# Decoder step in fp32 pairs: another spacing of the moving tiles, shifted weight rings, and four raw slots

**Profile.** How to read it: one execution, slowest core, us unless ns; L and a number is a source line. 1 busy time by engine, 2 the same in 40 slices (tenths; PEclk the granted TensorE clock), 3 DMA queues, 4 the chain that set the end, 5 groups by cost and what they waited for, 6 DMA issues and landing times.

```text
span 2308.7 us, 43800 instructions
## 1 busy us (share of the span) xinstructions
PE 2293.5 (99%) x18824; PEld 2283.7 (99%) x18824; DVE 1597.0 (69%) x2395; ACT 1015.7 (44%) x1125; POOL 0.2 (0%) x4
## 2 busy tenths in 40 slices
PE   9999999999999999999999999999999999999997
PEld 9999999999999999999999999999999999999997
DVE  8987865666665666666779788666666665666666
ACT  6434754433443433443544356444333444333444
POOL 0000000000000000000000000000000000000000
PEclk9999999999999999999999999999999999999999
DMA  8656465555555555555566565655555555555553
GB/s 293 209 166 200 157 204 183 182 181 185 183 174 183 182 180 189 182 172 185 192 206 200 161 201 168 193 183 174 192 183 183 183 174 183 183 181 187 182 172 112
DMA packets 119233, 426.04 MB, mean 185 GB/s; under 512 B 15488, under 2 KB 15744, under 8 KB 119040
## 3 DMA queue, kind: packets, MB, share of 16 engines
q1 hardware_dynamic: 112704, 407.95, 53.9%
q10 hardware_dynamic: 6336, 15.29, 1.9%
HBM read 413.71 MB, written 9.48 MB: 183 GB/s over the span
## 4 chain that ended last, share of the span: by engine, by line
PE 98%; DVE 1%; DMA 1%; ACT 0%; issue 0%; DVEq 0%; SPq 0%; ACTq 0%
PE bank L588 32%; PE bank L589 32%; PE bank L590 32%; PE bank L717 0%; DMA raw<-in_weights 0%; PE bank L744 0%; DMA x<-in_x_in 0%; DVE wl L820 0%; PE bank L708 0%; DVE x L1304 0%; PE bank L673 0%; PE bank L686 0%; PE bank L735 0%; PE bank L664 0%; DVE xl L862 0%
## 5 line engine op out<-in xcount | busy, mean ns | idle before, releaser
L265 ACT ACTIVATE wh<-raw 128x1024 fp32r<-128x1024 f32 x768 | 814.0, 1062 | 1227.4 <-PE bank L590 1216.1
L588 PE MATMUL bank<-xh,wh 128*128 128x264 f32 x4224 | 1208.6, 286 | 1.7 <-DVE wl L820 1.5
L589 PE MATMUL bank<-xl,wh 128*128 128x264 f32 x4224 | 1196.8, 283 | 0.0
L590 PE MATMUL bank<-xh,wl 128*128 128x264 f32 x4224 | 1196.0, 283 | 0.0
L820 DVE TENSOR_TENSOR wl<-raw,wh 128x1024 fp32r<-128x1024 f32 x768 | 915.9, 1219 | 13.4 <-ACT wh L265 6.8
L588 PEld LDWEIGHTS bank<-xh,wh 128*128 128x128 f32 x4224 | 795.7, 188 | 6.2 <-issue 2.7
L589 PEld LDWEIGHTS bank<-xl,wh 128*128 128x128 f32 x4224 | 796.2, 189 | 0.5
L590 PEld LDWEIGHTS bank<-xh,wl 128*128 128x128 f32 x4224 | 791.9, 187 | 0.0
L589 PE MATMUL bank<-ml,wh 128*128 128x264 f32 x1920 | 545.7, 284 | 0.0
L588 PE MATMUL bank<-mh,wh 128*128 128x264 f32 x1920 | 545.4, 284 | 0.0
L590 PE MATMUL bank<-mh,wl 128*128 128x264 f32 x1920 | 542.8, 283 | 0.0
(11 more groups left out here) (214 smaller groups left out, 687.7 us busy)
## 6 DMA issues: line engine op xcount, KB each, us to landing
raw<-in_weights SPq DMA_DIRECT2D x768, 512.0 KB, 4.1
s_own<-in_ret_state ACTq DMA_DIRECT2D x4, 512.0 KB, 3.4
k<-in_ret_state ACTq DMA_DIRECT2D x4, 512.0 KB, 5.0
out_new_ret_sample<-s_own ACTq DMA_DIRECT2D x4, 512.0 KB, 5.2
out_new_ret_sample<-k ACTq DMA_DIRECT2D x4, 512.0 KB, 5.0
x<-in_x_in SPq DMA_DIRECT2D x3, 528.0 KB, 8.5
dg<-in_ffn_state ACTq DMA_DIRECT2D x2, 528.0 KB, 3.3
out_new_ffn_sample<-dg ACTq DMA_DIRECT2D x2, 528.0 KB, 3.2
```

Source lines behind the costliest of these rows:

```text
L265: act.activation(wh[:, i, :], raw[:, i, :], ACT.Copy).then_inc(hi_made, 1)
L588: pe.matmul(out, w_hi, rh, start=first, stop=False)
L589: pe.matmul(out, w_hi, rl, start=False, stop=False)
L590: return pe.matmul(out, w_lo, rh, start=False, stop=last)
```

**Starting point.**

| what | value |
| --- | --- |
| median time of 3 runs | 2309.69 us (2309.67 to 2309.85) |
| the profiled execution's own time, by its span | 2308.7 us |
| TensorE matmul busy | 2293.5 us, 99%, 18824 instructions |
| VectorE busy | 1597.0 us, 69% |
| ScalarE busy | 1015.7 us, 44% |
| mean granted TensorE clock | 0.998 of full speed |
| HBM traffic | 183 GB/s over the span |

**Computes.**

```python
D_MODEL, SEQ, DEC_BATCH, DEPTH, D_FF = 2048, 256, 8, 2, 5632

def hybrid_layer(x, pos, st, wl):
    h = rmsnorm(x, g_mix)
    z = h @ w_in                                   # 2048 -> 11 * 512
    a_v, a_g, b_b, b_c, b_x, c_g, c_x, d_q, d_k, d_v, d_g = jnp.split(z, N_PROJ, axis=-1)
    ...
    mix = jnp.concatenate([y_a, y_b, y_c, y_d], axis=-1)
    x = x + mix @ w_out                            # 2048 -> 2048
    h2 = rmsnorm(x, g_ffn)
    gpre, new_conv_ffn = causal_dwconv(h2 @ w_ffn_gate, conv_ffn, w_conv_ffn)
    x = x + (jax.nn.silu(gpre) * (h2 @ w_ffn_up)) @ w_ffn_down
```

**Patch.** The tiles of `xh` and `xl`, and of the eight tiles that are left in `mh` and `ml`, are 1280 bytes apart (`ROW` = 320 elements, of which 264 are used), so each starts at the same address modulo 256. Tiles 8 to 15 of the mixers move to `mh_rest` and `ml_rest`, which keep 1056 bytes. The tensor `wf` (528 bytes in a partition) is placed ahead of `wh`, so that both weight rings begin 32 bytes further modulo 256 (before, `wh` and `wl` began at a multiple of 256). The ring `raw` has four slots instead of six, loads follow `lo` four chunks earlier instead of six, and `kv8` lies in a part of `dg`. A drain of VectorE moves from `v_diag(0)` to the end of `kv_split`. No instruction of TensorE is added or taken away.

```diff
 RING = 6
+RAW = 4
+ROW = 320
...
         x = sb("x", [P, KT, T])
-        xh, xl = sb("xh", [P, KT, T], F32R), sb("xl", [P, KT, T], F32R)
-        mh, ml = sb("mh", [P, KT, T], F32R), sb("ml", [P, KT, T], F32R)
-        raw = sb("raw", [P, RING, CHUNK])
+        xh, xl = sb("xh", [P, KT, ROW], F32R), sb("xl", [P, KT, ROW], F32R)
+        mh, ml = sb("mh", [P, 8, ROW], F32R), sb("ml", [P, 8, ROW], F32R)
+        wf = sb("wf", [P, FT, WF])
         wh, wl = sb("wh", [P, RING, CHUNK], F32R), sb("wl", [P, RING, CHUNK], F32R)
+        raw = sb("raw", [P, RAW, CHUNK])
+        mh_rest, ml_rest = sb("mh_rest", [P, 8, T], F32R), sb("ml_rest", [P, 8, T], F32R)
         av, ag, u, q, k = (sb(n, [P, 4, T]) for n in ("av", "ag", "u", "q", "k"))
         v, dg, cg, cx, e = (sb(n, [P, 4, T]) for n in ("v", "dg", "cg", "cx", "e"))
         sa = sb("sa", [P, 1024])
         s_own = sb("s_own", [P, B, CH])
-        kv8 = sb("kv8", [KV_ROWS, 2, HEADS, P])
 
         N_TAB = 2 * T + 2 * HEADS * CH + HEADS + B + 2 * P + 1 + 4
         tab = sb("tab", [P, N_TAB])
         gains = sb("gains", [P, 2 * DEPTH + 1, KT])
         par = sb("par", [P, HEADS, N_PAR])
-        wf = sb("wf", [P, FT, WF])
...
-        vd_v = [spare(mh, t, B * CH).rearrange("p (b v) -> p b v", b=B) for t in (8, 12)]
-        kv_parts = spare(ml, 8, 2 * HEADS * P).rearrange("p (c h d) -> p c h d", c=2, h=HEADS)
+        vd_v = [spare(mh_rest, t, B * CH).rearrange("p (b v) -> p b v", b=B) for t in (0, 4)]
+        kv8 = spare(dg, 0, 2 * HEADS * P).rearrange("p (c h d) -> p c h d", c=2, h=HEADS)
+        kv_parts = spare(ml_rest, 0, 2 * HEADS * P).rearrange("p (c h d) -> p c h d", c=2, h=HEADS)
         kv_rows = flat(cg)[:, 0:2 * HEADS * KV_ROWS].rearrange("p (c h r) -> p c h r", c=2, h=HEADS)
-        kv_hi = spare(ml, 12, 2 * HEADS * P).rearrange("p (c h d) -> p c h d", c=2, h=HEADS)
+        kv_hi = spare(ml_rest, 4, 2 * HEADS * P).rearrange("p (c h d) -> p c h d", c=2, h=HEADS)
...
 
-            return mh[:, 4 * half:4 * half + 4, :], ml[:, 4 * half:4 * half + 4, :]
+            return mh[:, 4 * half:4 * half + 4, 0:T], ml[:, 4 * half:4 * half + 4, 0:T]
+
+        def mixers(t0, nt):
+
+            return (mh[:, t0:t0 + nt, 0:T], ml[:, t0:t0 + nt, 0:T]) if t0 < 8 else \
+                (mh_rest[:, t0 - 8:t0 - 8 + nt, :], ml_rest[:, t0 - 8:t0 - 8 + nt, :])
+
+        def mixer(kk):
+
+            return mixers(kk, 1)[0][:, 0, :], mixers(kk, 1)[1][:, 0, :]
+
+        def normed(kk):
+
+            return xh[:, kk, 0:T], xl[:, kk, 0:T]
 
         def states(h):
             return s_own[:, :, :] if h % 2 == 0 else s_alt
 
         S = {n: Signal(sem(n), c, AHEAD.get(n, 0)) for n, c in SIGNALS.items()}
-        raw_loaded = [sem(f"raw_loaded{i}") for i in range(RING)]
+        raw_loaded = [sem(f"raw_loaded{i}") for i in range(RAW)]
...
             load_x(4)
-            load_first(4)
             sync.dma_start(tab[:, :], tab_in).then_inc(tab_loaded, 16)
-            load_first(5)
-            for c in range(RING, ALL):
-                sync.wait_ge(lo_made, c + 1 - RING)
-                sync.dma_start(raw[:, c % RING, :], w_in_all[c, :, :]).then_inc(raw_loaded[c % RING], 16)
+            for c in range(RAW, ALL):
+                sync.wait_ge(lo_made, c + 1 - RAW)
+                sync.dma_start(raw[:, c % RAW, :], w_in_all[c, :, :]).then_inc(raw_loaded[c % RAW], 16)
...
-                i = c % RING
-                act.wait_ge(raw_loaded[i], (c // RING + 1) * 16)
+                act.wait_ge(raw_loaded[c % RAW], (c // RAW + 1) * 16)
 
                 act.wait_ge(chunk_used.sem, c + 1)
-                act.activation(wh[:, i, :], raw[:, i, :], ACT.Copy).then_inc(hi_made, 1)
+                act.activation(wh[:, c % RING, :], raw[:, c % RAW, :], ACT.Copy).then_inc(hi_made, 1)
 
             def split_x(kk, gain):
 
-                act.activation(xh[:, kk, :], x[:, kk, :], ACT.Copy, scale=gain(kk)).then_inc(S["x_hi"].sem, 1)
+                act.activation(xh[:, kk, 0:T], x[:, kk, :], ACT.Copy, scale=gain(kk)).then_inc(S["x_hi"].sem, 1)
 
...
-                    n = three(bank[:, m, 0:T], i % RING, b, rh[:, kk, :], rl[:, kk, :], kk == 0, kk == 15)
+                    n = three(bank[:, m, 0:T], i % RING, b, *moving(kk), kk == 0, kk == 15)
...
-            def lo(i, made):
-
-                dve.wait_ge(hi_made, made)
-                tt(wl[:, i, :], raw[:, i, :], wh[:, i, :].bitcast(F32), ALU.subtract).then_inc(lo_made, 1)
+            def lo(c):
+
+                i = c % RING
+                dve.wait_ge(hi_made, c + 1)
+                tt(wl[:, i, :], raw[:, c % RAW, :], wh[:, i, :].bitcast(F32), ALU.subtract).then_inc(lo_made, 1)
...
                     for c in range(2):
                         stt(kv_parts[:, c, :, :], kv_hi[:, c, :, :].bitcast(F32), high_row[c], kv8[:, c, :, :], ALU.mult, ALU.add)
+                    dve.drain()
 
                 def v_diag(h):
                     def f():
                         if h > 1:
                             on("outer", l, h - 1)
-                        elif h == 0:
-                            dve.drain()
                         tt(vd_v[h % 2], kv_parts[:, 1, h, :].bitcast(F32).unsqueeze(1).broadcast_to([KV_ROWS, B, CH]),
```

More of the change, by code:

```diff
@@ L278, in mix_hi @@
                 act.wait_ge(ready.sem, ready.at(l, kr))
-                act.activation(mh[:, t0:t0 + nt, :], src, ACT.Copy).then_inc(S["mix_hi"].sem, 1)
+                act.activation(mixers(t0, nt)[0], src, ACT.Copy).then_inc(S["mix_hi"].sem, 1)
             def on(name, l, kk=1):
@@ L456, in f @@
                         tile_in(l, 40 + m)
-                        act.activation(mh[:, 12 + m, :], u[:, m, :], ACT.Copy).then_inc(S["mix_hi"].sem, 1)
+                        act.activation(mixer(12 + m)[0], u[:, m, :], ACT.Copy).then_inc(S["mix_hi"].sem, 1)
                     return f
@@ L590, in three, with stream_chunk @@
                 return pe.matmul(out, w_lo, rh, start=False, stop=last)
-            def stream_chunk(chunk, i, m, j, rh, rl, before=None, beside=None):
+            def stream_chunk(chunk, i, m, j, moving, before=None, beside=None):
                 pe.wait_ge(lo_made, chunk + 1)
@@ L604, in stream_chunk, with group @@
                         beside(b)
-            def group(chunk, i, tile, rh, rl, hooks=None, before=None, beside=None):
+            def group(chunk, i, tile, moving, hooks=None, before=None, beside=None):
                 for m in range(4):
@@ L610, in group @@
                     for j in range(2):
-                        stream_chunk(chunk + (2 * m + j), i + 2 * m + j, m, j, rh, rl, before if m == 0 else None,
+                        stream_chunk(chunk + (2 * m + j), i + 2 * m + j, m, j, moving, before if m == 0 else None,
                                      (beside or {}).get(m) if j == 0 else None)
@@ L614, in group, with group_in_halves @@
                         f()
-            def group_in_halves(chunk, i, tile, rh, rl, hooks=None, before=None):
+            def group_in_halves(chunk, i, tile, moving, hooks=None, before=None):
                 for j in range(2):
@@ L621, in group_in_halves @@
                             pe.wait_ge(bank_empty.sem, tile + (m + 1))
-                        stream_chunk(chunk + (4 * j + m), i + 4 * j + m, m, j, rh, rl, before if m == 0 else None)
+                        stream_chunk(chunk + (4 * j + m), i + 4 * j + m, m, j, moving, before if m == 0 else None)
                         for f in (hooks or {}).get((j, m), ()):
@@ L766, in norm_ready @@
                     return f
-                group_in_halves(c0, 0, t0, xh, xl, {(1, 1): [lambda: sum_squares(0)]}, norm_ready(l * 32))
+                group_in_halves(c0, 0, t0, normed, {(1, 1): [lambda: sum_squares(0)]}, norm_ready(l * 32))
                 for g in range(1, G_IN):
-                    group(c0 + g * 8, g * 8, t0 + g * 4, xh, xl, {m: hooks.get(4 * g + m, ()) for m in range(4)},
+                    group(c0 + g * 8, g * 8, t0 + g * 4, normed, {m: hooks.get(4 * g + m, ()) for m in range(4)},
                           beside={m: beside.get(4 * g + m) for m in range(4)})
@@ L778, in mixers_ready @@
                         on("mix_lo", l, kk - 8)
-                group_in_halves(c0 + G_IN * 8, G_IN * 8, t0 + G_IN * 4, mh, ml, None, mixers_ready)
+                group_in_halves(c0 + G_IN * 8, G_IN * 8, t0 + G_IN * 4, mixer, None, mixers_ready)
                 for g in range(G_IN + 1, G_GATE0):
-                    group(c0 + g * 8, g * 8, t0 + g * 4, mh, ml)
-                group_in_halves(c0 + G_GATE0 * 8, G_GATE0 * 8, t0 + G_GATE0 * 4, xh, xl, {(1, 1): [lambda: sum_squares(1)]},
+                    group(c0 + g * 8, g * 8, t0 + g * 4, mixer)
+                group_in_halves(c0 + G_GATE0 * 8, G_GATE0 * 8, t0 + G_GATE0 * 4, normed, {(1, 1): [lambda: sum_squares(1)]},
                                 norm_ready(l * 32 + KT))
                 on("std", l, 2)
```

(13 more changed lines are left out.)

**Forecast.** The prediction took TensorE, through the distance between matmuls, to bound the kernel from start to end. It took 15 us (0.02 us in each of 768 chunks) from 2309.7 us, giving 2294 us, with a range of 2250 to 2330 us.

**Effect.** Change in run time: -0.49%.

The changed kernel takes 2298.8 us (median, 2296.65 to 2300.08) where the kernel before takes 2309.77 us: 0.9951 of it, 95% interval 0.9937 to 0.9965, so 11 us or 0.5% faster. Its profiled execution has a span of 2296.9 us.

What follows compares the result with a forecast made beforehand.

Steps and rivals of the forecast that it cites:

- the four raw slots: Loads: about four chunks, 11.6 us, against 4.1 us to land; no steady TensorE wait, up to 3 us more at the start.
- What bounds the kernel: Whole kernel: TensorE bounds it from start to end, 98% of the chain; the distance from matmul to matmul counts.
- The cause: All matmuls: rate depends slightly, about 1%, on where the moving tile starts relative to the weights; the change fixes it.
- The order of the banks: Gate against down chunks, 2.90 and 2.93 us: named in brackets as differing besides the addresses streamed, with no size given.
- The size of the gain: All 768 chunks: triples of 0.36 us make a chunk 2.88 us, 0.02 us less, so 15 us less in all.
- the gain of up to 77 us: All 768 chunks: if every triple took 0.35 us, 0.10 us less per chunk, 77 us less in all.
- the bad case: All chunks: a bad fixed relation, 2.93 us, adds 23 us, ending near 2333 us; chance 0.23 for slower by over 0.2%.

**Why the prediction was right.**

The prediction was 2294 us with a range of 2250 to 2330 us, and faster as the likeliest; 2298.8 us came, beside 2309.77 us before. Its bound and its cause were right. How large the gain would be was in part luck, and what the four raw slots cost was left out of its sum. A chunk is 512 KB of weights, on which TensorE runs 24 matmuls, eight triples; there are 768 chunks.

**What bounds the kernel.** The prediction took the distance from one matmul to the next as the only thing that counts in the steady part. That holds but for about 1 us (below): after the change VectorE has worked 1597.0 us as before, TensorE's busy time fell from 2293.5 to 2278.3 us, and in 600 us of the second layer 5003 matmuls start instead of 4959.

**The cause.** The prediction read a down chunk of 2.93 us beside a gate chunk of 2.90 us, and a triple of 0.35 us, as a dependence of the rate on where the moving tile starts relative to the weights. This is the main cause of the measured gain, and the runs show it. The distance meant is the start of the weight rings minus that of the moving tile, modulo 256. With all normed and hidden tiles at one distance, the chunks of the MLP (gate, up and down; the 512 behind the first eight gate chunks of each layer) took 2880 ns at distances of 0, 32 and 64 bytes (120.0 ns a matmul), 2903 ns at 192 and 2960 ns at 128 (123.3 ns). In the kernel before, whose tiles are 1056 bytes apart and go through all eight multiples of 32, gate and up chunks took 2900 ns and down chunks 2907 or 2927 ns. So the rings moved by 96 bytes more, with everything else of the change in place, turned a gain of 11 us into a loss of 42 us (2352.15 us against 2310.36 us for the kernel before, run beside it). That it is the distance and not the place of the rings by itself, the old layout with only the rings moved by 32 bytes shows: the kernel took 2310.4 us, as before, and the lengths of the eight triples of a gate chunk (357 to 371 ns) were the same, each at the next block of the weights. A control inside the changed kernel says the same: in the output projection the chunks from tiles 0 to 7, which are 1280 bytes apart, have a median of 2880 ns, and those from tiles 8 to 15, which keep 1056 bytes, 2900 ns.

The order of the banks, the other thing in which a down chunk differs from a gate chunk, costs nothing by itself: with one distance for all tiles both take 2880 ns.

**The size of the gain: in part luck.** The prediction set triples of 0.36 us, 0.02 us less in each of 768 chunks, 15 us in all. The triples came out at 360 ns, and from chunk 16 to the last matmul the trace has 15.7 us less. But no row had 0.36 us: it lay between the mean of 0.363 us and a shortest triple of 0.35 us, and that 0.35 us came from two starts rounded to 0.01 us. By the unrounded starts that triple took 359 ns, and the shortest of the undisturbed ones 356 ns; so the gain of up to 77 us, from which the low end of the range came, had no ground, and no fixed distance gave a mean triple under 360 ns. That the distance of 32 bytes would be a good one was not read from anything either: the prediction gave the bad case 2333 us, already above its own range, and another distance gave 2352 us. The kernel with four raw slots and the old layout took 7.1 us more than the kernel before, the changed kernel 11.0 us less, so the layout is worth some 18 us.

**The step that was mis-sized: the four raw slots.** The prediction compared the 4.1 us of a load with four chunks, 11.6 us, saw no wait in the steady part, and allowed up to 3 us at the start, which it then left out of the sum. With four raw slots and the old layout the kernel took 2317.44 us against 2310.36 us, 7.1 us more; in the traces, the 16 chunks after the first matmul take 4.1 us more in the changed kernel and 5.3 us more with the four slots alone. At the start the load follows directly on the `lo` (VectorE's subtraction) that frees its slot: it lands after 4.27 us, ScalarE then copies that chunk ahead of the square root that the norm needs, and TensorE stands still for 3.2 us. After that pause come about 3.4 us at the half clock (1.2 GHz), matmuls 0.22 us apart instead of 0.12 us, some 1.6 us more. There was a wait in the steady part as well: ahead of each output projection VectorE makes several `lo` before the rest of the mixers, the last of them waits for a load (3.21 us) and its copy, and TensorE loses 0.5 us in each layer, with four slots in the old layout as in the changed kernel, and not with six. With 15 us from the matmuls and 4 to 7 us for the slots, the sum would have been 2299 to 2302 us, nearer to the measured 2298.8 us.

**What stays open.** The distance is not the whole rule. At a distance of 0 (the changed kernel without the shift, 2302.39 us) the MLP chunks take 2880 ns, but a part of the input projections and the first gate chunks take 2904 to 2918 ns; at 128, 15 chunks of the input projections take 2880 ns and not 2960 ns, and at 192, 14 of them take 2880 ns and not 2903 ns. These changes of the rate come after places where TensorE ran other matmuls, stood still or took tiles of other distances. In the changed kernel, at 32, every chunk from the normed tiles in which no two starts lie over 140 ns apart takes 2880 ns. In the traces this second rate makes up the 2.9 us that the kernel without the shift takes more behind chunk 16, so that is what the 32 bytes may bring; the medians differ by 3.6 us, with intervals that overlap.

Nor is the length of a chunk the sum of rates that belong to its distances. In the kernel before, the gate triple at a distance of 128 takes 358 ns and the one at 32 takes 371 ns; with one distance for all tiles it is 370 and 360 ns. And its down chunks, which together go through the same eight distances as a gate chunk, take 2917 ns in the mean and not 2900 ns, so the order of the distances counts too. Why the steady chunks take 2880 ns at 0, 32 and 64, 23 ns more at 192 and 80 ns more at 128 isn't shown; 96, 160 and 224 were not run, and 64 and 192 once each.

**What to carry to other kernels.**

A TensorE that is busy 100% of a stretch can still be slow: divide the stretch by the number of matmuls, and compare stages that have the same shapes but read other addresses. Take the starts unrounded, since the differences are a few ns. Where such stages differ, place the streamed tiles and the weight buffers at one fixed distance modulo 256 and try several values, since a fixed bad one (128 bytes here) costs more than the mixture did, and look at every stage, since one distance can have two rates. Slots taken from a prefetch ring to pay for it cost time where several chunks are needed in a row or a load's copy stands in an engine's program ahead of what everybody waits for: here at the start of the kernel and ahead of each output projection. That can't be read from the average room that a load has.

**What the runs showed of the hardware.**

- Matmuls of 128 x 128 weights with 264 columns (fp32r), at the full granted clock, follow each other at 120.0 ns at the best distances and at 123.3 ns in the MLP at a distance of 128 bytes. The Trainium skill, "TensorE: Matmul & The Clock Gate", section "Step-by-step: what each phase is for", describes a stream as one column a cycle; 264 columns would then be 110 ns at 2.4 GHz, an estimate from that page. Here it is 120.0 ns, 288 cycles at 2.4 GHz, at best, and it depends on addresses.
- The Trainium skill, "SBUF — State Buffer", section "Who interferes with whom", gives TensorE two independent read ports, one for the moving operand and one for the weights. The runs don't bear out full independence: weight rings moved by 96 bytes changed the MLP's rate by 2.8% (2880 to 2960 ns a chunk), with the same instructions. The extra time doesn't depend on how busy VectorE is: in a down chunk at a distance of 128 bytes VectorE waits 1.1 us for TensorE and works in the rest, and the eight triples of the chunk still have 369 and 371 ns by turns. So I take it to arise within TensorE's own reads; that was not measured by itself.
- A pause of 3.2 us was followed by some 3.4 us at the half clock in the profiled execution of the changed kernel, as was one of 3.5 us with four raw slots alone; in the profiled execution of the changed kernel without the shift of the rings a pause of 3.0 us was not (mean granted clock 1.00 from 30 to 45 us). That can be part of the spread of the changed kernel's times, but not all of it: the mean clock was 0.998 at 2296.65 us and at 2298.97 us, 0.997 at 2298.64 us and 0.996 at 2300.08 us.
- At one and the same distance a stream of such matmuls can hold one of two rates over many chunks: 2880 and 2904 to 2918 ns a chunk at 0 bytes, 2880 and 2960 ns at 128, 2880 and 2903 ns at 192.
